# Gate and up projections by a one-level Strassen scheme, with operand sums on GpSimd, in a two-layer decoder step

## What was changed

Gate and up weights are taken two hidden tiles at a time (a step). The 1024x256 weight block and the 1024x520 activations are each cut in 2 by 2 blocks and multiplied by seven block products in place of eight (7 x 4 x 3 = 84 matmuls of 260 columns a step, where the same two tiles took 96). The seven combinations of the activations are made once for each block (`h7_hi`, `h7_lo`). The four combinations of the weights are made by GpSimd in each step (`sums_pool`); then ScalarE and VectorE split all seven blocks (the first two in one instruction). Results are combined on ScalarE (three copies) and VectorE (five additions), multiplied by the row norm in one instruction of 1040 columns, and GpSimd multiplies silu by up, 1040 columns for a pair of gate and up steps. The 11 pairs of a feed-forward block go in parts of 4, 4 and 3, each followed by its share of the down projection, which is added to x three times; the matmul count of the down projections stays. Memory is laid out anew to hold all this, and the stages beside the feed-forward blocks are adapted to it.

```diff
+BLK = KD // 2 * P
+PARTS = (4, 4, 3)
+PAIRS = sum(PARTS)
+FP = 2 * max(PARTS)
+R1, RA = 0, 2 * KD * T * 4
+RH = RA + 2 * FP * T * 4
+RW = RH + 2 * 4 * 7 * HALF * 4
+RT = RW + 8 * HALF * 4
+Step = namedtuple("Step", "kind q ql part i k0 kt")
...
-        h_hi = sb("h_hi", [P, KD, T], F32R)
-        w_hi = sb("w_hi", [P, 2, SLAB], F32R)
-        w_lo = sb("w_lo", [P, 2, SLAB], F32R)
+        w_hi = sb("w_hi", [P, 2, KD * P], F32R)
+        w_lo = sb("w_lo", [P, 2, KD * P], F32R)
...
-        def hidden_dve(dve, a, f):
-            dve.wait_ge(act_fn, a["fn"] + f + 1)
-            dve.wait_ge(evac, a["tile"] + 2 * f + 2)
-            dve.tensor_tensor(s_prod[:, :], s_act[:, :], s_up[:, :], ALU.mult).then_inc(prod_ok, 1)
-            dve.wait_ge(a_hi_ok, a["hid"] + f + 1)
-            dve.tensor_tensor(a_lo[:, ds(f, 1), :].rearrange("p a t -> p (a t)"), s_prod[:, :],
-                              a_hi[:, ds(f, 1), :].rearrange("p a t -> p (a t)").bitcast(F32),
-                              ALU.subtract).then_inc(a_lo_ok, 1)
...
-            def step(f, s):
-                scaled(dve, s_gate[:, :], s, n0 + 2 * f - 2)
-                split_lo(dve, n0 + 2 * f, 0)
-                scaled(dve, s_up[:, :], s + 1, n0 + 2 * f - 1)
-                split_lo(dve, n0 + 2 * f + 1, 1)
-                hidden_dve(dve, a, f - 1)
...
-            def gate_or_up(f, c, s, wait_h=False, free=None):
-                pe.wait_ge(slab_lo, n0 + 2 * f + c + 1)
-                pe.wait_ge(evac, t0 + 2 * f + c - 3 if free is None else free)
-                wait_k = (lambda k: pe.wait_ge(h_lo_ok, a["xt"] - KD + k + 1)) if wait_h else None
-                ins = products(pe, slot(s), c, 0, range(KD), h_hi, h_lo, 0, True, True, wait_k)
-                ins.then_inc(slab_used, 1)
...
+        PLAN = []
+        for part, pairs in enumerate(PARTS):
+            first = sum(PARTS[:part])
+            for ql in range(pairs):
+                for kind in ("gate", "up"):
+                    PLAN.append(Step(kind, first + ql, ql, part, 0, 0, KD))
+            for i in range(KD // 2):
+                PLAN.append(Step("down", first + pairs - 1, pairs - 1, part, i, 2 * first, 2 * pairs))
...
+        def slot_of(hi, wx, r):
+            if r in (1, 2, 3):
+                return wx[:, r - 1, :]
+            return (hi[:, 0, :], hi[:, 1, 0:BLK], hi[:, 1, BLK:])[(0, 4, 5).index(r)]
...
+        BANK = (0, 1, 2, 3, 0, 1, 2)
+        ROW = (0, 1, 3, 5, 4, 6, 2)
+        READY = (1, 1, 2, 3, 4, 5, 6)
...
+        def sums_pool(pool, fi, s):
+            st, n = PLAN[s], sum_at(fi, s)
+            a11, a12, a21, a22 = (quarter(s % 2, b, o) for b in range(2) for o in range(2))
+            s1, s3, s2, s4 = (s_sum[:, b, :].rearrange("p (k c) -> p k c", c=P) for b in range(4))
+            ups = [t for t in range(s) if PLAN[t].kind != "down"]
+            pool.wait_ge(raw_in[s % 2][0], raw_at(fi, s))
+            pool.wait_ge(raw_in[s % 2][1], raw_at(fi, s))
+            def free(r):
+                if ups:
+                    pool.wait_ge(part_lo, split_at(fi, ups[-1]) + r)
+            free(2)
+            pool.tensor_tensor(s1, a21, a22, ALU.add).then_inc(s_sum_ok, 1)
+            free(3)
+            pool.tensor_tensor(s3, a11, a21, ALU.subtract).then_inc(s_sum_ok, 1)
+            free(4)
+            pool.wait_ge(s_sum_ok, n + 1)
+            pool.tensor_tensor(s2, s1, a11, ALU.subtract).then_inc(s_sum_ok, 1)
+            free(6)
+            pool.wait_ge(s_sum_ok, n + 3)
+            pool.tensor_tensor(s4, a12, s2, ALU.subtract).then_inc(s_sum_ok, 1)
+        def ffn_pool(pool, fi):
...
+            for s in range(1, STEPS):
+                if PLAN[s].kind != "down":
+                    sums_pool(pool, fi, s)
...
+                if s > 1 and PLAN[s - 2].kind == "up":
+                    pool.wait_ge(scaled_ok, scale_at(fi, s - 2) + 1)
+                    pool.wait_ge(act_fn, up["fn"] + PLAN[s - 2].q + 1)
+                    pool.tensor_tensor(s_up2, s_act2[:, :, :], s_up2, ALU.mult).then_inc(prod_ok, 1)
...
+        def part_hi_act(act, fi, s, r):
+            st, prev = PLAN[s], PLAN[s - 1] if s else None
+            c = s % 2
+            down = st.kind == "down"
+            if down or r in (0, 4):
+                act.wait_ge(raw_in[c][r if down else r // 4], raw_at(fi, s))
+            else:
+                act.wait_ge(s_sum_ok, sum_at(fi, s) + (1, 2, 3, 5).index(r) + 1)
...
+            elif prev.kind != "down":
+                act.wait_ge(part_mm, part_at(fi, s - 1) + ((2, 7)[r] if down else r + 2))
+            elif down:
+                act.wait_ge(part_mm, part_at(fi, s - 1) + (2 if r else int(st.i == 3)))
+            else:
+                act.wait_ge(part_mm, part_at(fi, s - 1) + (1, 0, 0, 0, 2, 2)[r])
+            act.activation(split_target(w_hi, wx_hi, s, r), split_source(s, r), ACT.Copy).then_inc(part_hi, 1)
+        def part_lo_dve(dve, fi, s, r):
+            dve.wait_ge(part_hi, split_at(fi, s) + r + 1)
+            dve.tensor_tensor(split_target(w_lo, wx_lo, s, r), split_source(s, r), split_target(w_hi, wx_hi, s, r).bitcast(F32),
+                              ALU.subtract).then_inc(part_lo, 1)
...
+            for s, st in enumerate(PLAN):
+                down_next = s + 1 < STEPS and PLAN[s + 1].kind == "down"
+                if st.kind != "down":
+                    if s == 0:
+                        act.wait_ge(h7_lo_ok, 12 * fi + 12)
+                    if st.kind == "up" and st.q:
+                        act.wait_ge(a_lo_ok, up["hid"] + st.q)
+                    kept(s, 1, 0)
+                    ahead(s + 1, 0)
+                    if st.kind == "up":
+                        silu(st.q, s - 1)
+                    kept(s, 3, 3)
+                    if not down_next:
+                        ahead(s + 1, 1)
+                    if st.kind == "gate" and st.ql:
+                        hidden_hi(PLAN[s - 1])
+                    if not down_next:
+                        ahead(s + 1, 2)
+                    kept(s, 5, 1)
+                    if not down_next:
+                        ahead(s + 1, 3, 4)
+                    if s == 0:
+                        stat_act(act, up, 1)
+                    ahead(s + 1, *((1,) if down_next else (5,)))
...
+            def block(s, p, n, bank, other):
+                dve.wait_ge(part_mm, part_at(fi, s) + p)
+                dve.tensor_tensor(block_of(PLAN[s], n), bank_of(s, bank), block_of(PLAN[s], other), ALU.add).then_inc(block_ok, 1)
+            def whole_block(s):
+                st = PLAN[s]
+                c = s_gate2 if st.kind == "gate" else s_up2
+                if s == 0:
+                    dve.wait_ge(rms_ok, up["norm"] + 1)
+                dve.wait_ge(block_ok, block_at(fi, s) + 5)
+                dve.tensor_tensor(c, c, rms[:, :].unsqueeze(1).broadcast_to([P, 2, T]), ALU.mult).then_inc(scaled_ok, 1)
+            def hidden_lo(st):
+                dve.wait_ge(a_hi_ok, up["hid"] + st.q + 1)
+                dve.tensor_tensor(a_lo[:, 2 * st.ql:2 * st.ql + 2, :], s_up2,
+                                  a_hi[:, 2 * st.ql:2 * st.ql + 2, :].bitcast(F32), ALU.subtract).then_inc(a_lo_ok, 1)
...
+            for s, st in enumerate(PLAN):
+                down_next = s + 1 < STEPS and PLAN[s + 1].kind == "down"
+                if st.kind != "down":
+                    dve.wait_ge(kept_ok, kept_at(fi, s) + 1)
+                    block(s, 2, 0, 1, 0)
+                    ahead(s + 1, 0)
+                    if st.kind == "gate" and st.ql:
+                        hidden_lo(PLAN[s - 1])
+                    if not down_next:
+                        ahead(s + 1, 1, 2)
+                    dve.wait_ge(kept_ok, kept_at(fi, s) + 3)
+                    block(s, 5, 2, 3, 1)
+                    dve.wait_ge(block_ok, block_at(fi, s) + 2)
+                    dve.tensor_tensor(block_of(st, 3), block_of(st, 2), block_of(st, 3), ALU.add).then_inc(block_ok, 1)
+                    if not down_next:
+                        ahead(s + 1, 3)
+                    block(s, 6, 2, 1, 2)
+                    if not down_next:
+                        ahead(s + 1, 4)
+                    block(s, 7, 1, 2, 1)
+                    whole_block(s)
+                    ahead(s + 1, *((1,) if down_next else (5,)))
+                else:
+                    if st.i == 0:
+                        hidden_lo(PLAN[s - 1])
+                    if st.part == LAST and st.i:
+                        x_post_dve(dve, down, layer, 2 * second + 1, 2 * st.i - 1)
+                    ffn_add(dve, fi, s, 0)
+                    ahead(s + 1, 0)
+                    if not down_next:
+                        ahead(s + 1, 1, 2, 3)
+                    if st.part == LAST and st.i < 3:
+                        x_post_dve(dve, down, layer, 2 * second + 1, 2 * st.i)
+                    if st.part < LAST or st.i < 3:
+                        ffn_add(dve, fi, s, 1)
```

(288 more changed lines are left out.)

475 lines of the change are left out of this document (208 added, 267 removed).

## The computation

```python
def swiglu(h, wg, wu, wd):
    return (jax.nn.silu(h @ wg) * (h @ wu)) @ wd

for i in range(DEPTH):
    xp = xp + 0.5 * swiglu(rmsnorm(xp, norm_ffn1[i]), ffn1_wg[i], ffn1_wu[i], ffn1_wd[i])
    ...
    xp = xp + op.reshape(Bp, Tp, D_MODEL) @ attn_w_o[j]
    ...
    xp = xp + 0.5 * swiglu(rmsnorm(xp, norm_ffn2[i]), ffn2_wg[i], ffn2_wu[i], ffn2_wd[i])
    xp = xp + jax.nn.sigmoid(rmsnorm(xp, norm_ple[i]) @ ple_w_gate[i]) * (p_prompt[i].astype(xp.dtype) @ ple_w_proj[i])
```

## Baseline

| | value |
|---|---|
| median of 3 runs | 2283.02 us (2282.66 to 2284.05) |
| span of the profiled execution | 2285.3 us |
| TensorE matmul busy | 2200.2 us, 96% of the span, 17965 instructions |
| VectorE busy | 1096.7 us, 48% |
| ScalarE busy | 752.6 us, 33% |
| GpSimd busy | 171.3 us, 7% |
| transfers | 247.65 MB, mean 108 GB/s |

### One profiled run, no edit

How to read it: one execution, slowest core, us unless ns; L and a number is a source line. 1 busy time by engine, 2 the same in 40 slices (tenths; PEclk the granted TensorE clock), 3 DMA queues, 4 the chain that set the end, 5 groups by cost and what they waited for, 6 DMA issues and landing times. The chain is left out here.

```text
span 2285.3 us, 43475 instructions
## 1 busy us (share of the span) xinstructions
PE 2200.2 (96%) x17965; PEld 2103.6 (92%) x17965; DVE 1096.7 (48%) x1281; ACT 752.6 (33%) x1012; POOL 171.3 (7%) x169
## 2 busy tenths in 40 slices
PE   7999999979998999999999999999999899999998
PEld 7999999967776999999999999999875899999998
DVE  4444433368885444443345444433535644443344
ACT  4222222446663422222234222222212532222223
POOL 2000001010000100000102010001123100000100
PEclk9999999989998999999999999999999999999999
DMA  3333333435663333333223333332654223333322
GB/s 116 90 89 89 101 92 91 148 102 185 222 222 116 98 92 92 92 102 89 86 78 98 108 116 108 103 91 81 169 162 129 68 86 90 91 92 107 88 71 84
DMA packets 378699, 247.65 MB, mean 108 GB/s; under 512 B 8250, under 2 KB 362202, under 8 KB 378616
## 3 DMA queue, kind: packets, MB, share of 16 engines
q1 hardware_dynamic: 365944, 227.44, 33.0%
q0 software_dynamic: 3968, 14.79, 2.6%
q10 hardware_dynamic: 8704, 4.26, 0.7%
HBM read 232.92 MB, written 13.53 MB: 108 GB/s over the span
## 5 line engine op out<-in xcount | busy, mean ns | idle before, releaser
L255 PE MATMUL ps<-h_hi,w_hi 128*128 128x260 f32 x3712 | 757.6, 285 | 13.8 <-DVE w_lo L244 9.3
L255 PE MATMUL ps<-h_hi,w_lo 128*128 128x260 f32 x3712 | 750.3, 284 | 0.0
L255 PE MATMUL ps<-h_lo,w_hi 128*128 128x260 f32 x3712 | 748.8, 283 | 0.0
L240 ACT ACTIVATE w_hi<-w_raw 128x1024 fp32r<-128x1024 f32 (+1 forms) x314 | 353.8, 1127 | 1104.3 <-PE ps L255 1076.5
L255 PEld LDWEIGHTS ps<-h_hi,w_hi 128*128 128x128 f32 x3712 | 575.7, 189 | 26.5 <-issue 11.1
L255 PEld LDWEIGHTS ps<-h_hi,w_lo 128*128 128x128 f32 x3712 | 574.6, 189 | 0.0
L255 PEld LDWEIGHTS ps<-h_lo,w_hi 128*128 128x128 f32 x3712 | 573.5, 189 | 0.0
L244 DVE TENSOR_TENSOR w_lo<-w_raw,w_hi 128x1024 fp32r<-128x1024 f32 (+1 forms) x316 | 418.9, 1326 | 270.8 <-ACT w_hi L240 270.4
L255 PE MATMUL ps<-a_hi,w_hi 128*128 128x260 f32 x1408 | 283.7, 283 | 0.0
L255 PE MATMUL ps<-a_hi,w_lo 128*128 128x260 f32 x1408 | 283.1, 282 | 0.0
L255 PE MATMUL ps<-a_lo,w_hi 128*128 128x260 f32 x1408 | 282.5, 282 | 0.0
(11 more groups left out here) (235 smaller groups left out, 1593.7 us busy)
## 6 DMA issues: line engine op xcount, KB each, us to landing
w_raw<-in_ffn_wg SPq DMA_DIRECT2D x88, 512.0 KB, 3.8
w_raw<-in_ffn_wu SPq DMA_DIRECT2D x88, 512.0 KB, 3.8
w_raw<-in_ffn_wd SPq DMA_DIRECT2D x64, 704.0 KB, 4.4
kc<-in_cache_k SPq DMA_DIRECT2D x32, 512.0 KB, 5.7
vc<-in_cache_v SPq DMA_DIRECT2D x28, 512.0 KB, 6.1
w_raw<-in_attn_w_qkv SPq DMA_DIRECT2D x24, 512.0 KB, 4.7
g<-g_rows POOLq DMA_DIRECT2D x32, 268.0 KB, 5.2
w_raw<-in_ple_w_gate SPq DMA_DIRECT2D x16, 512.0 KB, 3.8
```

The lines of the kernel that those rows point to most:

```text
L240: act.activation(w_hi[:, j, 0:cols], w_raw[:, j, 0:cols], ACT.Copy).then_inc(slab_hi, 1)
L255: ins = pe.matmul(out[:, b_, :], a[:, j, w], b[:, k0 + k, b_ * HALF:(b_ + 1) * HALF], start=(first and k == kts[0] and n == 0), stop=(last ...
```

## Expected

The prediction took VectorE, blocked by GpSimd's SBUF reads, to set the pace: 8.5 + 6.4 - 1.6 = 13.3 us a step, some 12.3 with overlap, against 11.45, so 75 us lost over 88 steps. Predicted 2355 us, 2200 to 2440.

## Measured

New time over old: 1.048, so slower.

The changed kernel took 2392.83 us (median of 4 runs, 2388.2 to 2394.36), against 2282.84 us before (2280.13 to 2284.05): a ratio of 1.048, 95% interval 1.0465 to 1.0495. That is slower by 110 us, though TensorE issues 1056 matmuls fewer. The predicted time was 2355 us, in a range of 2200 to 2440 us.

What follows compares the result with a forecast made beforehand.

Steps and rivals of the forecast that it cites:

- that step: VectorE beside GpSimd reads: a low-part subtraction takes 1.83 us, not 1.23; a multiplication with PSUM input stays at 0.70 us.
- The length of a step: Gate and up steps: 8.5 us VectorE plus 6.4 us GpSimd minus 1.6 us PSUM additions, about 13.3 us, leaving some 12.3.
- the overlap of instruction ends: In each gate or up step, instruction ends overlap by about 0.1 us each, cutting 13.3 us to some 12.3 us.
- 75 us: Loss over the gate and up steps: 88 x (12.3 - 11.45) us, where 126 us could be won.
- The prediction's sum: 88 gate and up steps at 12.3 us against 11.45 us, 75 us lost; part boundaries taken as even.
- the boundaries between the parts of a block: Wait for hidden tiles before a down part, against weights made ready during the previous one: taken as even.
- The other side: Waits in the step let GpSimd work while VectorE idles; step near 10.4 us, time 2190 us; chance of faster 0.31.

## Looking back

### Why the prediction was right, and where it was short

**Main cause.** The seven-product scheme saves 12 of 96 matmuls a step, and the new work around it keeps VectorE from feeding TensorE. In the middle of a part, 168 matmuls of two steps took 26.6 us where 20.0 us are their own rate. Most of that is not work but blocking: nearly all of VectorE's new instructions read both inputs from SBUF, GpSimd reads SBUF for the weight sums and the product, and the two engines shut each other out. When the sums were replaced by fills of the same length that read nothing, with all waits and all other instructions kept, the kernel fell from 2392.8 to 2219.9 us, below the 2283 us from which the change set out. That run leaves the sums out of the computation, but not their time on GpSimd (556.7 us of fills for 520.4 us of sums).

**What the blocking costs.** With sums and product all on VectorE, where GpSimd has neither left, the splits and additions took 176.0 us (1024 columns), 174.9, 63.3 and 60.1 us (512 columns), 40.0 us (260 columns, both inputs in SBUF) and 111.3 us (the multiplication by the norm). In the changed kernel the same ones took 249.6, 270.7, 133.5, 67.9, 75.1 and 114.7 us: 286 us more, 3.2 us in each of 88 steps. 352 additions of 260 columns with PSUM as one input stayed between 414 and 429 ns. The prediction read this from the trace of before, where a split beside a GpSimd addition took 1.83 us and not 1.23, and a multiplication with a PSUM input kept its 0.70 us; that step held.

The Trainium skill says the same in "SBUF — State Buffer", section "Who interferes with whom": a VectorE instruction with two SBUF inputs contends with a GpSimd instruction that reads SBUF, and not with one that only writes it. The traces agree on both halves: 2.20 us for a split of 1024 columns beside a sum, 1.21 us beside a fill.

**The length of a step.** The prediction added VectorE's time and GpSimd's, less the part that has a PSUM input, and came to 13.3 us a step, 12.3 us with the overlap of instruction ends, against 11.45 us. In the middle of a part a gate and an up step took 26.6 us, 13.3 us each: in most parts the multiplication by the norm starts 11.0 and 15.6 us after the one before it, in turn. That this is also the sum without the overlap is chance: VectorE was busy for 23.02 of the 26.6 us, 11.5 us a step with all that it was held up, and the rest is nearly all one wait of 3.45 us for the product, which the sum did not hold. At the end of a part, where a down part follows and fewer splits are due, it starts 12.9 and 6.0 us after it. In all, the four blocks lost 55 us (43.3 us in the trace, and 11.5 us that only moved to the stretch before, since the norm now stands 24 matmuls later in a block), where the prediction had 75 us. That is 12.1 us a step on average, close to the 12.3 us predicted, but in part by luck: the time that VectorE was held up was taken too high, the wait was left out, and the shorter steps at the end of a part were not foreseen.

**A wait that the prediction did not price.** In a gate step VectorE waits 3.4 us for the product, which runs after the last sum on GpSimd and then goes through ScalarE; the waits sum to 151.3 us. With the product on VectorE that wait falls to 1.1 us and the kernel to 2336.2 us, 57 us less, for 54.6 us of new VectorE work. But the wait costs only as long as VectorE is the limit: in the run whose sums read nothing it was still 135.0 us and TensorE had no gap in the middle of a part.

**The term that was left out: the way into a block.** The prediction's sum prices the 88 steps and takes the boundaries between the parts of a block (the wait before a down part) as even. It has no term for the start of a block, and no run isolates the boundaries. At the start the seven activation combinations are made on VectorE and ScalarE from the last tiles of x, behind the first weight splits in VectorE's order. The way into the four blocks grew by 63.4 us, of which 11.5 us is the later norm; 52 us were not in the sum. Some 7 us of them lie in the convolution stage ahead of the fourth block (173.6 us in place of 166.2 us for as many matmuls), so about 45 us are left for the starts. With 20 us less than predicted lost inside the blocks, the 52 us are nearly all of why the time came out 38 us above the 2355 us predicted. Before one block, the kernel before and the changed one, 46 us that end at the norm:

```profile
735.00:781.00 46.00, 46.00 (x383) 45.88 (x382) 20.77 (x24) 20.73 (x27) 13.04 (x8) 1.00 0.35 103
```

```profile
775.00:821.00 46.00, 42.19 (x320) 41.23 (x319) 36.35 (x41) 25.39 (x39) 24.51 (x15) 0.93 0.35 103
```

383 matmuls against 320, with VectorE busy for 36 us of the 46. In VectorE's order:

```profile
796.23 0.70 DVE L341 SCALAR_TENSOR_TENSOR x<-ps,x 128x520 f32<-128x520 f32 x1
797.39 2.38 DVE L592 TENSOR_TENSOR w_lo<-w_raw,w_hi 128x1024 fp32r<-128x1024 f32 x1 [0.46 <-ACT w_hi L588]
...
802.56 4.09 DVE L592 TENSOR_TENSOR wx_lo<-s_sum,wx_hi 128x512 fp32r<-128x512 f32 x3
806.58 0.69 DVE L341 SCALAR_TENSOR_TENSOR x<-ps,x 128x520 f32<-128x520 f32 x1
```

The last tile of x is added at 806.58, 10.4 us after the one before, behind splits that GpSimd's sums hold up; in the kernel before it was 5.8 us (766.99 and 772.76). What the sums block is the smaller share of this loss: without reading sums the way into the blocks was still 49.8 us longer, in place of 63.4 us. That the order and the amount of the work at a block's start make the rest is read from the traces; no run changed it.

**The other side.** The prediction's way to a gain was a step near 10.4 us, 2190 us, if GpSimd could work while VectorE idles. A step at the rate of the matmuls does exist, and 2219.9 us was measured, but only with the reads gone; the sums do not find their place in VectorE's gaps by themselves.

**What was not settled.** TensorE's granted clock fell from 0.988 to 0.968 in the mean (0.980 in the run whose sums read nothing). How much of the loss passes through it was not measured. An estimate bounds it. With half the clock at the lower of the two levels (1.2 and 2.4 GHz), a mean of 0.968 stands for some 153 us spent there, 0.988 for some 55 us, and 0.980 for some 89 us. At that level a matmul came every 0.217 us (258.87 to 261.04 us of the changed kernel, ten matmuls) and not every 0.119 us, so at most about 44 of the 110 us lost, and 29 of the 173 us that went with the reads, are the clock's. Why the convolution stage took 7 us more stays open too; its granted clock was 0.93 and not 0.96, and its wait for the transfer of `g` 12.4 us and not 9.0 us.

### What to carry to other kernels

When work is moved to GpSimd to relieve VectorE, count which instructions on either side read SBUF: those of VectorE with two SBUF inputs and the reading ones of GpSimd add up, where they meet, as if on one engine, while a PSUM input or a GpSimd instruction that only writes runs beside them. Here VectorE did sums and product itself, 303 us of instructions, in 123 us less than with GpSimd's help. And price what a scheme adds at the start of each stage as well as in its loop: about 45 us lay there.

### What was not expected

- GpSimd pays for the blocking too: the product of 1040 columns took 3.42 us right behind a sum, with a split of VectorE running across its start, and 2.48 us in the run without reading sums (214.53 in its timeline).
- A lower clock came behind the gaps. Right behind the 26.6 us in which TensorE issued 168 matmuls, where 223 fit, and a gap of 2.85 us before 258.52, the granted clock of the next stretch is 0.82, so part of it ran at 1.2 and not 2.4 GHz:

```profile
256.60:276.00 19.40, 17.48 (x123) 17.51 (x124) 15.90 (x17) 9.02 (x16) 10.32 (x6) 0.82 0.39 110
```

123 matmuls took 19.4 us, of which TensorE was idle for 1.9 us; at 0.1193 us each they are 14.7 us. The slow ones are still gate and up matmuls; the down projection of this part starts only at 285.4 us.
